# The attention's values product joins the next even step's insertion, and clearing moves to GpSimd

## What was changed

- In `pair`, the values product of a query block no longer follows the odd step's projection. It stands first in the insertion of the next even step, ahead of the scores. The last pair but one gets its third block's product before the branch products.
- In `pair_values`, the product with the meta tokens' values (128 by 128) comes first, then the products of 64 columns for the two heads.
- On VectorE, the copy of a pair's output moves from step 2 to step 3. In step 5 the second half of the convolution's input is multiplied after the two scans, ahead of the last subtraction, and no longer after it.
- GpSimd clears `kl` and the three gate-row tiles at the start; VectorE waits once for it. Two of the three gate rows are filled right after the first head, no longer in the second head's steps.

```diff
+            for lo in kl:
+                for c in range(2):
+                    pool.memset(lo[MAP[1 - c], c, :].bitcast(F32), 0.0)
+            for r in (r_iw, r_mt, r_nm):
+                ins = pool.memset(r[:].bitcast(F32), 0.0)
+            ins.then_inc(S["blank"], 1)
...
+                pe.matmul(oo[:, 0, at], s_vmp[:, par, :], s_aTm[:], start=True, stop=False, skip_group_check=True)
                 for k in range(d + 1):
                     for c in range(2):
                         r = slice(c * QD, (c + 1) * QD)
-                        pe.matmul(oo[r, 0, at], s_vt[:, par, k, r], s_aT[:, c, k, :], start=(k == 0), stop=False,
-                                  skip_group_check=True)
-                pe.matmul(oo[:, 0, at], s_vmp[:, par, :], s_aTm[:], start=False, stop=True,
-                          skip_group_check=True).then_inc(MX["pv"], 1)
+                        ins = pe.matmul(oo[r, 0, at], s_vt[:, par, k, r], s_aT[:, c, k, :], start=False, stop=(k == d),
+                                        skip_group_check=True)
+                ins.then_inc(MX["pv"], 1)
...
                     if t % 2 == 0:
+                        if t < 4 and prev2:
+                            pair_values(p - 2, NT - 2 + t // 2, par)
+                        if t >= 4 and prev:
+                            pair_values(p - 1, t // 2 - 2, 1 - par)
                         if prev:
                             pair_scores(p - 1, t // 2, 1 - par)
...
-                    else:
-                        if t == 1 and prev2:
-                            pair_values(p - 2, NT - 1, par)
-                        if t > 1 and prev:
-                            pair_values(p - 1, t // 2 - 1, 1 - par)
...
             p = NP - 1
+            pair_values(p - 1, NT - 2, 0)
             meta_queries(0, 0)
...
             def gate_rows(r, row):
-                link(dve.memset(r[:].bitcast(F32), 0.0))
...
-                    if b < 3 and prev and not prev2:
-                        if b == 0:
-                            dve.wait_ge(G["step"], GATE_STEP["weights"])
-                        gate_rows(*((r_iw, g_iw), (r_mt, g_mt), (r_nm, g_nm))[b])
+                    if b == 0 and prev and not prev2:
+                        dve.wait_ge(G["step"], GATE_STEP["weights"])
+                        gate_rows(r_iw, g_iw)
...
-            for lo in kl:
-                for c in range(2):
-                    ins = dve.memset(lo[MAP[1 - c], c, :].bitcast(F32), 0.0)
-            link(ins)
+            dve.wait_ge(S["blank"], 1)
             head(0, 0, prev=False, prev2=False)
+            dve.wait_ge(G["step"], GATE_STEP["rows"])
+            gate_rows(r_mt, g_mt)
+            gate_rows(r_nm, g_nm)
...
-                    if t == 2 and prev2:
+                    if t == 3 and prev2:
                         copy_o(p - 2)
...
-                            if prev and hf == 0:
-                                weights(p - 1, t // 2)
+                        conv_in(0)
+                        if prev:
+                            weights(p - 1, t // 2, late=lambda: conv_in(1))
+                        else:
+                            conv_in(1)
```

More of the change, by code:

```diff
@@ L412, in two_models @@
         dve_chain = sem("dve_chain")
-        S = sems("setup", "rows_in first_in meta_in zeros consts ones turned copied lam_step meta_step")
+        S = sems("setup", "rows_in first_in meta_in zeros consts ones turned copied lam_step meta_step blank")
         N = sems("norm", "done summed power1 gained residual squared power2 scaled turned rounded split eps")
@@ L2778, in pair, with conv_in @@
                     if t == 5:
-                        for hf in range(2):
+                        def conv_in(hf):
                             dve.wait_ge(MX["c"], p * 2 + (hf + 1))
```

## What the kernel has to compute

```python
def hybrid_mixer(xn, w_in, conv_w_mix, w_proj_conv, w_proj_attn, b_gate, w_out):
    h = xn @ w_in
    b_c, c_c, h_c, q, k, v, g_conv, g_attn = jnp.split(h, list(splits), axis=-1)
    y_conv = b_c * causal_dwconv_2(c_c * h_c, conv_w_mix)      # "x" is c_c * h_c
    branch_conv = y_conv @ w_proj_conv
    o = stick_breaking_attention(q, k, v)                      # 16 heads of 64
    branch_attn = o.reshape(bsz, seq_len, D_ATTN) @ w_proj_attn
    merged = gate_conv * branch_conv + gate_attn * branch_attn
    return merged @ w_out

# stick_breaking_attention, one block of 128 queries, 16 meta tokens ahead of 512 positions
z = jnp.einsum("bqhd,bkhd->bhqk", qb, kb) * scale
log_beta = jax.nn.log_sigmoid(z)
log_fail = jnp.where(causal, log_beta - z, 0.0)
survive = lax.cumsum(log_fail, axis=3, reverse=True) - log_fail
a = jnp.where(causal, jnp.exp(log_beta + survive), 0.0)
o = jnp.einsum("bhqk,bkhd->bqhd", a, vb)
```

## Where the time went without the edit

| what | value |
|---|---|
| median of three runs | 1961.91 us |
| the profiled execution's own time | 1960.64 us |
| its span | 1958.9 us |
| TensorE busy (PE) | 1942.1 us, 99% |
| VectorE busy (DVE) | 1068.2 us, 55% |
| ScalarE busy (ACT) | 763.0 us, 39% |
| GpSimd busy (POOL) | 65.0 us, 3% |
| PE's share of the chain that ended last | 95% |
| granted TensorE clock | 0.999 of full speed |
| VectorE's clearing of `kl` (4 memsets, from 32.88 us) | 2.37 us |
| VectorE's clearing of the three gate rows | 0.48 us each |

### Its profile

How to read it: one execution, slowest core, us unless ns; L and a number is a source line. 1 busy time by engine, 2 the same in 40 slices (tenths; PEclk the granted TensorE clock), 3 DMA queues, 4 the chain that set the end, 5 groups by cost and what they waited for, 6 DMA issues and landing times.

```text
span 1958.9 us, 30946 instructions
## 1 busy us (share of the span) xinstructions
PE 1942.1 (99%) x11880; PEld 1689.5 (86%) x11880; DVE 1068.2 (55%) x1619; ACT 763.0 (39%) x1249; POOL 65.0 (3%) x112
## 2 busy tenths in 40 slices
PE   8999999999999999999999999999999999999998
PEld 7888888888888788888899999999999799899886
DVE  6777777666344355542535555555666464444333
ACT  5544443233233233322435554555642242333222
POOL 2000000000011000000100000000000010000000
PEclk9999999999999999999999999999999999999999
DMA  6222222322323323323232222222122233232321
GB/s 176 76 66 74 75 65 56 85 75 75 119 83 109 88 86 87 94 98 108 66 107 76 66 76 76 76 70 80 57 76 87 86 97 97 86 96 86 107 97 54
DMA packets 244002, 167.25 MB, mean 85 GB/s; under 512 B 5293, under 2 KB 231701, under 8 KB 243910
## 3 DMA queue, kind: packets, MB, share of 16 engines
q1 hardware_dynamic: 242224, 160.98, 27.4%
q10 hardware_dynamic: 1286, 4.23, 0.7%
q0 software_dynamic: 400, 0.72, 0.1%
HBM read 163.81 MB, written 2.10 MB: 85 GB/s over the span
## 4 chain that ended last, share of the span: by engine, by line
PE 95%; DVE 3%; ACT 1%; issue 1%; DMA 1%; POOL 0%; SPq 0%; ACTq 0%; DVEq 0%
PE pj L1805 9%; PE pj L1803 9%; PE pj L1804 9%; PE pj L1264 9%; PE pj L1263 9%; PE pj L1265 9%; PE zz L1264 2%; PE zz L1263 2%; PE zz L1265 2%; PE zz L1320 2%; PE oa L1320 2%; PE zz L1322 2%; PE tr L1322 2%; PE oa L1322 2%; PE tr L1320 2%; PE tr L1321 2%
## 5 line engine op out<-in xcount | busy, mean ns | idle before, releaser
L2123 DVE TENSOR_TENSOR w_lo<-raw,w_hi 128x1024 fp32r<-128x1024 f32 x299 | 365.4, 1223 | 294.0 <-ACT w_hi L648 289.5
L648 ACT ACTIVATE w_hi<-raw 128x1024 fp32r<-128x1024 f32 x299 | 314.7, 1054 | 213.7 <-PE tr L1322 139.9
L1803 PE MATMUL pj<-x_hi,w_hi 128*128 128x258 f32 (+1 forms) x1280 | 366.9, 287 | 0.0
L1805 PE MATMUL pj<-x_hi,w_lo 128*128 128x258 f32 (+1 forms) x1280 | 361.6, 283 | 0.0
L1804 PE MATMUL pj<-x_lo,w_hi 128*128 128x258 f32 (+1 forms) x1280 | 361.1, 282 | 0.0
L1263 PE MATMUL pj<-x_hi,w_hi 128*128 128x512 f32 x760 | 305.8, 402 | 0.7 <-DVE qs L2275 0.7
L1264 PE MATMUL pj<-x_lo,w_hi 128*128 128x512 f32 x760 | 300.7, 396 | 0.0
L1265 PE MATMUL pj<-x_hi,w_lo 128*128 128x512 f32 x760 | 298.8, 393 | 0.0
L1804 PEld LDWEIGHTS pj<-x_lo,w_hi 128*128 128x128 f32 x1280 | 241.9, 189 | 0.8
L1803 PEld LDWEIGHTS pj<-x_hi,w_hi 128*128 128x128 f32 x1280 | 241.5, 189 | 0.9
L1805 PEld LDWEIGHTS pj<-x_hi,w_lo 128*128 128x128 f32 x1280 | 241.5, 189 | 0.0
(11 more groups left out here) (622 smaller groups left out, 3543.2 us busy)
## 6 DMA issues: line engine op xcount, KB each, us to landing
raw<-in_l_w_in_dram SPq DMA_DIRECT2D x113, 512.0 KB, 4.0
raw<-in_w_in_dram SPq DMA_DIRECT2D x64, 512.0 KB, 4.0
raw<-in_w_up_gate_dram SPq DMA_DIRECT2D x44, 512.0 KB, 3.7
raw<-in_l_w_out_dram SPq DMA_DIRECT2D x32, 512.0 KB, 3.3
raw<-in_w_down_dram SPq DMA_DIRECT2D x22, 512.0 KB, 3.3
raw<-in_w_proj_conv_dram SPq DMA_DIRECT2D x8, 512.0 KB, 3.7
raw<-in_w_proj_attn_dram SPq DMA_DIRECT2D x8, 512.0 KB, 3.7
raw<-in_w_out_dram SPq DMA_DIRECT2D x8, 512.0 KB, 3.2
```

Source lines behind the costliest of these rows:

```text
L648: act.activation(w_hi[:, slot], raw[:, slot], ACT.Copy).then_inc(hi_done, 1)
L1803: pe.matmul(dst, w_hi[:, slot, k, :], hi[:, k, tok], start=(k == 0), stop=False)
L1805: ins = pe.matmul(dst, w_lo[:, slot, k, :], hi[:, k, tok], start=False, stop=(k == KD - 1))
L2123: dve.tensor_tensor(w_lo[:, slot], raw[:, slot], w_hi[:, slot].bitcast(F32), ALU.subtract).then_inc(lo_done, 1)
```

## Expected

TensorE, busy 99% of the span, was taken as the bound, so time could come only from its instruction spacing and a few start waits. Sum: 1961.9 - 5.4 (insertions) - 0.5 (start) = 1956.0 us, range 1952.5 to 1960.0.

## Timing with the edit

About level: a run takes 0.23% less time than it did.

The changed kernel takes 1957.84 us (1956.13 to 1958.39, 13 runs) against 1962.01 us before (1960.37 to 1964.06): 4.2 us or 0.2% less, ratio 0.9977 with a 95% interval of 0.9969 to 0.9985. The traced execution took 1957.01 us, its span is 1955.2 us.

What follows compares the result with a forecast made beforehand.

Steps and rivals of the forecast that it cites:

- The size per insertion: Values products merged into the next even step on TensorE: 0.2 us for each of 27 insertions, 5.4 us, bounds 2.4 and 8.
- the way out of the insertion that disappears: First projection after the lone values product on TensorE: 0.20 instead of 0.12 us, so 0.09 us surely goes per insertion.
- about 0.1 more from the order: Full product first, 64-column ones next to the scores: about 0.1 us more saved per insertion from the remaining switches.
- lower bound of 2.4 us: Least gain claimed for the merged insertions, counting only the saved exit from the 64-column form: 2.4 us.
- The convolution's second half: VectorE, ending at 1223.66, would be 0.45 us late; ahead of the 0.99 us subtraction it ends near 1222.7, earning nothing alone.
- My strongest way to a slower kernel: VectorE and ScalarE free pj late: 0.4 us wait in 27 steps, 10.8 us, making 1966.8 us; slower given 0.06.
- The start: 2.37 us of clearing leaves VectorE, TensorE's 0.7 us query wait goes, gate rows add about 2.2 us: 0.5 us net gain.

## Looking back

### Why the prediction was right

I forecast 1956.0 us (1952.5 to 1960.0), faster. Measured were 1957.84 us against 1962.01, and 1956.54 against 1961.95 in a second set: 4.2 and 5.4 us less, where I had forecast 5.9.

**The main cause** is one change of the PE array's shape fewer around every values product, 0.19 us each. The product has a full 128-column part and parts of 64 columns, and the scores use 64 rows. Only where the values stand in the scores' insertion and the 64-column parts stand last, right beside the scores, does the array go from one to the other without the full form between them. A pair of heads then takes 57.06 us instead of 57.82, and 26 such insertions make 4.9 us. Merged with the old order a pair took 57.85 us and the kernel 1961.35; with the new order but not merged 57.80 us and 1961.34; beside 1961.8 to 1962.0 for the kernel before. Both parts are needed, and each alone is worth nothing that the times show. That it is the number of shape changes that counts, five instead of six from the projection ahead of the first insertion to the one behind the second (the 32-column product among the transposes makes two of them in both kernels), is read from the distances between starts; they also show that the changes do not all cost the same. The Trainium skill states in TensorEngine Tiling (Array Packing), Tiling Modes, that changing the tiling mode, and not just the tile, drains TensorE; the traces agree that such a change takes time (the first 64-column product started 0.21 us after a projection, a full one 0.12 us after it); that the time is a drain they cannot show.

**The size per insertion was right, its parts were not.** I took 0.2 us: 0.09 surely from the way out of the insertion that disappears, and about 0.1 more from the order, for which I had no row. That the two came to the measured 0.19 us was partly luck. I called the first a lower bound of 2.4 us. It is none: with the insertions merged and the old order kept nothing was gained. The distance of the first projection behind an insertion did shrink from 0.20 to 0.12 us where the lone one had stood, but the step from the full product into the 64-row scores, in the same insertion, took it back: 0.42 us from the full product's start to the scores', where before the full product was followed by a projection after 0.24 us. Had the change kept the order, my lower bound would have been wrong by all of it. I also counted 27 insertions for 26.

**The convolution's second half.** This is a product on VectorE that frees a PSUM bank for TensorE's next step. I said that it would be late by 0.45 us if left in its place and that moving it protects the gain without earning any. With it put back TensorE waited 0.39 us in each of seven pairs, a pair took 57.71 us, and the kernel 1960.93. That held, and the price was higher than the wait: 0.65 us per pair. Moved, it ended 0.2 us ahead of TensorE's need, where I had reckoned with 0.5. My strongest way to a slower kernel, 0.4 us of wait on such banks in each of 27 steps, did not come: with the change TensorE waits for no other engine in the eight pairs, as before.

**The start.** I expected 0.5 us net from the clearing on GpSimd, with the 2.2 us of gate rows added to VectorE ahead of the second head hidden in its idle time. With these two moves alone the net was 0.7 us in the trace (TensorE from 17 to 75 us), but not for that reason. VectorE had 0.8 us of idle time there and not 2.2, so the added gate rows were not hidden, and TensorE waited 1.4 us for the first head's gate. That wait stood in for three others: 0.7 us for the query's rest, 0.5 for the low part of the keys and 0.8 of issue. Near 410 us the six traces with this start were 0.4 to 0.9 us ahead of the kernel before, the changed kernel's first trace 0.4, and the one with the old start 0.1. By the times the start alone (1961.19 us beside 1961.81) can't be told from no change.

**What the sum left out.** In the trace TensorE was 5.4 us ahead after the last pair; the median moved 4.2. In the trace 1.6 us of it went to a stretch of about 3 us in which TensorE was granted 1.2 instead of 2.4 GHz, near 1561 us. A second trace of the same kernel had it near 1437 us. The trace of the kernel before had none, and its runs fall in two groups, near 1960.3 and near 1962 us (20 of 51 runs of the later comparisons under 1961). The 21 runs of the changed kernel reach down to 1956.1 us; its two traced executions less their slow stretch would be 1955.4 and 1955.0 us. The fastest of the 21 runs is 0.7 us above that, so each of its executions may well pay for at least one, and this estimate would explain why the low ends of the two kernels lie only 4.2 us apart. Stretches near 678 us stand in traces with and without the merging. All four traces of kernels with both merging and the new order have one near 1437 or 1561 us, and none of the other four has. This points to the change making them more frequent; with one or two traces of each kernel it is not shown, and why it would do so stays open. It cannot be every execution of every such kernel: with the convolution's half put back, the traced execution less its three stretches would be 1959.3 us, and three of the 11 runs took 1959.2 to 1959.5.

The Trainium skill, TensorE: Matmul & The Clock Gate, Part 1, has two levels for the clock, 1.2 GHz for an idle and 2.4 GHz for a busy TensorE. The two levels are what these traces show; an idle TensorE is not, since the matmuls followed each other with no more than 0.24 us of idle time ahead of the fall; what came before it was a run of small ones (8 rows by 4 columns at 1558 us, 32 by 4 at 1434 us). Such a run does not bring the fall by itself: both stand in the kernel before too (at 1563 and 1440 us), with no fall behind them.

### What to carry to other kernels

When TensorE is busy 99% of the time, read the distances between matmul starts, not the busy share: where products of other shapes are inserted, count how often the array's shape changes, and try an order in which packed forms (64 columns, 64 rows) stand next to each other and the full ones at the ends. Merging the insertions was not enough in itself here. Then look at what the removed pause gave the other engines: here 0.2 us of slack remained on one PSUM bank, and one VectorE instruction put back behind another cost 0.65 us per pair.

### What I had not expected of the hardware

- Here a change from the full form to 64 rows cost more right after a float32 product than it does after a projection: 0.42 us from the start of the full product to the scores, against 0.24 us to a projection and 0.21 from a projection to the scores (0.33 with the ordinary 0.12 taken off once).
- Two packed forms next to each other, 64 columns and then 64 rows, cost no more here than 64 columns and then the full form: 0.59 us from the start of eight products to what follows, in both.
- The granted clock fell to half for about 3 us in six of seven traces taken after the change (the two of the changed kernel and four of the five variants), with TensorE issuing all the time, near one or more of three places (678, 1437 and 1561 us), 1.4 to 1.6 us each. Every fall came within 1.5 us of the end of some 1.9 us of matmuls with few rows (1 row by 512 columns at 675 us, 32 by 4, or 8 by 4); the same matmuls stood without a fall in the kernel before. The kernel with the convolution's half put back had three such stretches in its trace, which took 1963.94 us where the median was 1960.93.
